# A decoder step on one core: prompt attention that takes the query blocks of each head in the order of 4, 1, 3 and 2 blocks of keys

**Trace summary.** The page is one execution under the profiler, slowest core; times in us unless marked ns, Lnnn a source line. Parts: engine busy times, 40 slices in busy tenths (PEclk is TensorE's granted clock), DMA queues, the critical chain, the costliest instruction groups (busy, mean ns, idle before and its releaser), DMA issues.

```text
span 3063.1 us, 53546 instructions
## 1 busy us (share of the span) xinstructions
PE 2936.9 (96%) x21801; PEld 2857.1 (93%) x21801; DVE 1186.0 (39%) x1913; ACT 760.3 (25%) x1176; POOL 147.3 (5%) x351
## 2 busy tenths in 40 slices
PE   6999999978989888899999999999999999999999
PEld 5999999968977766799999999999999999999999
DVE  3332124424222155433454523545335453354532
ACT  3222226630020244222222212222112222122221
POOL 0000000010100001000000000001000000000000
PEclk9999999996567888699999999999999999999999
DMA  5232222210024200333322233222332223322223
GB/s 189 85 102 89 89 89 82 81 61 1 0 88 152 72 1 1 108 115 114 98 89 89 77 89 96 88 89 77 88 96 89 89 80 85 95 89 89 85 81 130
DMA packets 91781, 261.04 MB, mean 85 GB/s; under 512 B 10274, under 2 KB 27202, under 8 KB 89458
## 3 DMA queue, kind: packets, MB, share of 16 engines
q1 hardware_dynamic: 88562, 245.77, 25.2%
q10 hardware_dynamic: 2992, 13.01, 1.3%
q0 software_dynamic: 144, 1.11, 0.1%
HBM read 247.54 MB, written 16.50 MB: 86 GB/s over the span
## 4 chain that ended last, share of the span: by engine, by line
PE 73%; DVE 2%; ACT 1%; issue 1%; DMA 0%; SPq 0%; DVEq 0%; PEldq 0%
PE ps L570 72%; PE ps L574 1%; DVE arena L1853 0%; DVE arena L1851 0%; DMA arena<-in_state_gdn 0%; ACT arena L1370 0%; SPq L496 0%; DVE arena L1706 0%; DVE arena L1789 0%; ACT arena L1363 0%; DVE arena L1690 0%; DVE arena L1703 0%; DVE arena L1878 0%; ACT arena L1291 0%; ACT arena L1380 0%
## 5 line engine op out<-in xcount | busy, mean ns | idle before, releaser
L1529 DVE TENSOR_TENSOR w_lo<-w_whole,w_hi 128x1024 fp32r<-128x1024 f32 (+2 forms) x432 | 486.5, 1126 | 1342.3 <-ACT w_hi L1148 1338.7
L1148 ACT ACTIVATE w_hi<-w_whole 128x1024 fp32r<-128x1024 f32 (+2 forms) x432 | 422.6, 979 | 1523.3 <-PE ps L570 1522.6
L570 PE MATMUL ps<-arena 128*128 128x128 f32 (+19 forms) x2594 | 532.2, 379 | 73.1 <-ACT arena L1132 10.2
L570 PE MATMUL ps<-h_hi,w_hi 128*128 128x272 f32 x2816 | 581.0, 287 | 0.0
L570 PEld LDWEIGHTS ps<-arena 128*128 128x128 f32 (+7 forms) x2594 | 455.5, 258 | 134.0 <-issue 39.8
L570 PE MATMUL ps<-h_hi,w_lo 128*128 128x272 f32 x2816 | 578.9, 288 | 0.0
L570 PEld LDWEIGHTS ps<-h_hi,w_lo 128*128 128x128 f32 x2816 | 438.5, 188 | 0.0
L570 PEld LDWEIGHTS ps<-h_hi,w_hi 128*128 128x128 f32 x2816 | 438.3, 188 | 0.1
L570 PE MATMUL ps<-h_lo,w_hi 128*128 128x272 f32 x1760 | 361.4, 287 | 0.0
L570 PE MATMUL ps<-x_hi,w_hi 128*128 128x272 f32 x1568 | 328.4, 291 | 10.7 <-DVE x_lo L1524 10.2
L570 PE MATMUL ps<-x_hi,w_lo 128*128 128x272 f32 x1568 | 323.3, 288 | 0.0
(11 more groups left out here) (226 smaller groups left out, 2319.7 us busy)
## 6 DMA issues: line engine op xcount, KB each, us to landing
w_whole<-in_w_up SPq DMA_DIRECT2D x176, 512.0 KB, 3.4
w_whole<-in_w_proj SPq DMA_DIRECT2D x96, 512.0 KB, 3.7
w_whole<-in_w_dn SPq DMA_DIRECT2D x64, 384.0 KB, 3.1
w_whole<-in_w_dn SPq DMA_DIRECT2D x64, 320.0 KB, 2.9
w_whole<-in_w_o SPq DMA_DIRECT2D x32, 512.0 KB, 3.5
arena<-in_w1c SPq DMA_DIRECT2D x8, 1024.0 KB, 7.4
arena<-in_cache_kt SPq DMA_DIRECT2D x48, 128.0 KB, 3.4
arena<-in_x_t SPq DMA_DIRECT2D x4, 1088.0 KB, 16.4
```

What stands on the lines that cost most here:

```text
L570: return e.matmul(out, lhsT, rhs, start=start, stop=stop, skip_group_check=True)
L1148: e.activation(whi[h % 2][:, 0:n], raw[h % SLOTS][:, 0:n], ACT.Copy).then_inc(w_hi, 1)
L1529: e.tensor_tensor(wlo[h % 2][:, 0:n], raw[h % SLOTS][:, 0:n], whi_f[h % 2][:, 0:n], ALU.subtract).then_inc(w_lo, 1)
```

**Timings so far.**

| what | value |
|---|---|
| median of 3 runs (lowest to highest) | 3060.78 us (3058.39 to 3061.39) |
| the profiled execution | 3064.83 us, span 3063.1 us |
| mean granted TensorE clock | 0.943 |
| PE busy | 2936.9 us, 96% of the span |
| DVE, ACT, POOL busy | 39%, 25%, 5% |
| the changed stage | from 1076.8 to 1231.0 us of the span |

**Task.**

```python
def slc_attend(q, q_pos, idx, kb, vb, rel_bias):     # kind 0: selected blocks
    s = jnp.einsum('btgrd,bgtmd->bgrtm', q, ks) + bias
    p = masked_softmax(s, (dist >= 0)[:, :, None])
    return jnp.einsum('bgrtm,bgtmd->btgrd', p, vs)
def win_attend_banded(q, k, v, rel_bias):            # kind 1: window of 512
    s = jnp.einsum('bnqgrd,bnkgd->bgrnqk', qb, kw) + bias
    p = masked_softmax(s, (dist >= 0) & (dist <= WINDOW) & (kpos >= 0))
    return jnp.einsum('bgrnqk,bnkgd->bnqgrd', p, vw)
o = gates[0] * o_cmp + gates[1] * o_slc + gates[2] * o_win
```

**Change tried.** The list of steps takes each head's query blocks in another order, and the place in `values` that waits for a PSUM bank to be read goes by the step's number in its head and not by the block:

```diff
-        ATT = [(h, i) for h in range(QH) for i in range(4)]
+        ATT = [(h, i) for h in range(QH) for i in (3, 0, 2, 1)]
...
             def values(s):
                 h, i = ATT[s]
                 y = bank(h % 2, P, P, P * i)
-                if i == 0 and h >= 2:
+                if s % 4 == 0 and h >= 2:
                     e.wait_ge(a_ye, h - 1)
```

**Effect.** The edit hardly moved the run time (+0.34%).

The changed kernel takes 3071.16 us (median of 8 runs, 3065.64 to 3075.16) against 3060.81 us before (8 runs, 3057.75 to 3061.39): a ratio of 1.0034, 95% interval 1.0023 to 1.0045, or 10.4 us slower. 3072.5 us was predicted.

The account below looks back on a forecast made before the run. PE, busy over 96% of the span, was taken as the bound. Periods +12.0 and ends -0.3 gave +11.7 us: 3076.5 us from the profiled 3064.83, or 3072.5 us against the median; range 3067 to 3078 us.

Parts of the forecast that it names:

- the periods: Between step 4's bias additions: 17.49, 19.03 or 20.57 us by stretch at clock 0.50; six take 121.88 us, 12.0 more.
- the ends: Attention stage's start 4.5 us earlier, first period 1.9 us shorter, drain after the last step 4 6.1 us longer: -0.3 us.
- the base: Starting time for the sum: profiled execution 3064.83 us, 4.05 us above the median; forecast 3076.5 us, or 3072.5 against the median.
- Gap A: PE's wait behind step 4's score, ended by step 3's copies: 2.41 us, 2.55 with the pause, against 2.54 before.
- the pause inside the turn: In the turn behind Gap A, PE waits for the second copy on ACT: 0.14 us more.
- Gap B: New PE wait behind step 3's score, for step 4's copies at step 1's turn: 0.87 plus 0.37, 1.24 us a head.
- How often the stretch is long: Long stretches at clock 0.50 behind Gap A: five of six periods assumed, against two of six before; long costs 1.54 us more.
- The signs: Profile after: two PE gaps a head, about 2.4 and 0.9 us; periods 19.0 to 20.6; stage ending 10 to 13 us later.
- the clock holds behind gap A: First rival: no low stretches behind Gap A, periods of 17.49 us, -8.3 us in all, 3052.5 us; chance 0.05.
- Gap B was not hidden: Third rival, denied here: a long low stretch covers Gap B; periods about 19.33 + 0.1 us, 3067.2 us; chance 0.08.
- Gaps B of 0.9 us cost no clock by themselves: Fourth rival, denied here: half of the gaps B bring another 3.4 us at 0.50, 7.7 us more, 3080 us; chance 0.10.
- Short stretches in every head: Second rival: the clock returns early behind Gap A, making all stretches short; +4.0 us, 3064.8 us; chance 0.09.

Follow-up runs that it names:

- the second trace: The changed kernel run once more, with nothing changed, for another trace: 3074.1 us, ratio 1.0035; its traced execution had a span of 3072.3 us.
- all heads but the last: The changed kernel with the last head back in the order of 1, 2, 3 and 4 blocks: 3072.1 us, ratio 1.0034.
- the last experiment: The kernel before with the order of 4, 3, 2 and 1 blocks and copies ahead of exponentials in every round on ACT: 3032.2 us, ratio 0.9905.

**Why the prediction was right.**

The mechanism held: each gap came where it was forecast, by the copies that were forecast, at nearly the sizes forecast. That the sum came within 1.4 us of the time is luck in part, as the points on the periods, the ends and the base say.

**Gap A stays.** 2.41 us was worked out, 2.43 us measured. For the pause inside the turn behind it the sum had 0.14 us; the turn took 0.72 us to the next start where four transposes took 0.53, 0.19 us more.

**Gap B.** The sum had 0.87 us and then 0.37 us. The records give the same: the work before it starts at 1140.18, lasts 2.28 us until another product could start (2.44 less the 0.16 us that the last one's end lies beyond that), and the turn starts at 1143.33, 0.87 us later; the second transpose starts 0.48 us behind the first, 0.37 more than a transpose takes. That it is the cause is shown from three sides: without it the loss is gone (ratio 0.9999, and the stage 9.8 to 16.9 us shorter), at a held clock the new order costs 1.32 us a head, 10.7 us over the stage, and the ends hold none of it.

**The periods.** 17.49, 19.03 and 20.57 us were named for no stretch, a short one and a long one; 17.47, 19.05 to 19.13 and 20.2 to 20.5 us were found. **How often the stretch is long** was a choice, five of six. In the second trace it is five of six, in the first it is three, with two short and one head without; so the choice was met in one trace and missed in the other by 5 us (121.9 against 116.9), and no row of before gave it. The stretches are the difference between the two traces; that they also spread the other runs, 3065.6 to 3075.2 us, is inferred.

**The ends.** The start took 2.1 us in both traces (2.0 expected) and the drain 24.9 us (1208.28 to 1233.22; 24.5 expected). The first period was 14.34 us in one trace and 17.32 us in the other, where 17.5 was taken at full clock; the nearer one holds a long stretch at 0.50, behind the first head's gap B of 1.62 us, and so is near by luck.

**The base.** The profiled execution of before lay 4 us above its median. Later runs of the same kernel went up to 3065.4 us, so that it was an ordinary run. The sum was worked out from it and then added to the median, whose pattern of stretches isn't known. Against the profiled execution the two traces of the changed kernel are 2.0 and 9.3 us slower and their stages 4.1 and 11.2 us longer, where 11.7 was forecast; so the choice of the base is part of the luck.

**The signs.** Two that the prediction named did not come in the first trace: one head had the clock at 1.00 behind gap A, and the stage ended 2.2 us later (1233.2 against 1231.0) and not 10 to 13; in the second trace it ended 9.5 us later (1240.5).

**The rivals.** That the clock holds behind gap A was real, in one head of one trace (1120.5 to 1154.6 us at 1.00), but not in most. Gap B was not hidden: of the 23 waits 7 are gaps A, and 16 are two for each of 8 gaps B. In one head only it was in part, 0.34 us for 0.71, behind a long stretch that reached into the turn of step 4. Gaps B of 0.9 us cost no clock by themselves: it stayed at 1.00 with them from 1090 to 1205 us where gap A was taken away, and no stretch starts behind one in either trace. The longer one of the first head did cost it in the second trace. Whether gaps B make the stretches behind gap A long more often is not settled: three and five of six were long with them, two of six before, three of six where gap B alone was taken away. Short stretches in every head did not come: five of six were long in the second trace, though fewer transposes now follow gap A. The Trainium skill's rule that full clock does not engage for transposes (TensorE: Matmul & The Clock Gate, Part 4: PE-mode transpose) would, as the prediction read it, have made them short; as in the earlier trace rows, the trace does not bear it out.

**What to carry to other kernels.**

In a pipeline over steps of unequal size, ask for each long latency which work stands behind the instruction that starts it, and which part ends it: here the largest score needs the largest pieces behind it, and no large copy may stand on the path of the next. Interleaving large and small steps evens out the sum of work per round and not that cover. On an engine that runs its part in program order it pays to try the older work, which is ready (the copies), ahead of the newer (the exponentials): that was worth 19 us here, the best order of steps tried 15, and both together 29. And a time holds more than the stage that was changed: beside it, compare the stages and what lies behind them.

**What was not expected of the hardware.**

Two gaps a head of 0.75 and 0.81 us left the clock at 1.00 for 110 us, while one of 2.43 us was followed by 0.50 in most heads, though not in all. A gap's price is thus not in proportion: the 2.43 us cost a head a further 1.6 to 3.0 us (periods of 19.05 to 20.5 us against 17.47). Nor does the length of one gap settle it: a wait of 1.36 us was followed by 0.50 in every second head of one trace (the copies ahead, in the order of before), and the first head's gap B was followed by it in the second trace of the changed kernel, at 1.62 us, and not in the first, at 1.90 us.

And the part between the stage and the dense tail gave some gains back: it took 55.1 to 55.2 us in the kernels before and after, and 57.8 to 60.7 us in eight of the experiments, seven whose stages ended sooner than before and one whose stage ended later (1235.7 us, all heads but the last). When the stage ends doesn't settle it: with the copies ahead in the order of before, it ended at 1217.8 us, 13 us sooner than before, and the part took 55.2 us. The windows of the part, in the kernel before and in the last experiment, show what got slower:

```profile
1231.00:1286.20 55.20, 43.19 (x288) 38.17 (x289) 22.09 (x58) 14.63 (x34) 2.30 (x2) 0.62 0.35 125
...
1191.90:1252.60 60.70, 48.66 (x288) 41.45 (x288) 22.06 (x58) 14.65 (x35) 2.30 (x2) 0.56 0.33 113
```

The number of PE's instructions is the same and the other engines are busy as long; PE is busy 5.5 us longer, at a mean clock of 0.56 and not 0.62. So it is PE at the lower clock for longer. Why the clock stays down longer there was not tried, and stays open.
